# The last residual addition split between VectorE and GpSimd, and the output stored tile by tile

## The diff under test

In the last stage VectorE still makes all eight scaled products, now in five scratch buffers in turn, but adds only the even tiles. GpSimd adds the odd ones, each after its product, and signals them with a semaphore of its own. The store on ScalarE's queue is gone: SyncE, whose queue brought the weights, issues one store per tile as soon as that tile is added, in the order 0 to 7, and waits for the last.

```diff
         root("post_ffn", TX)
-        act.wait_ge(*added["post_ffn", KD - 1])
-        S.dma_start(out.rearrange("k p t -> p k t"), x2).then_inc(*out_stored.tick("all", by=16))
-        act.wait_ge(*out_stored["all"])
...
         feed_forward("up2", 0, SEG_X, "g2", (g2_hi, g2_lo), "conv_ffn2", [2, 1, 0], 0, after_down)
-        add_normed("post_ffn", "post_ffn", None)
+        factor = invert("post_ffn", TX)
+        for k in range(KD):
+            t = scratch[k % 5][:, 0:TX]
+            if k >= 5:
+                dve.wait_ge(*(last_added if k % 2 == 0 else added)["post_ffn", k - 5])
+            V.scalar_tensor_tensor(t, y2[:, k, :], param("post_ffn", k), factor[:, 0:TX], ALU.mult, ALU.mult
+                                   ).then_inc(*normed.tick(("post_ffn", k),
+                                                           bank=("spread", "post_ffn") if k == KD - 1 else None))
+            if k % 2 == 0:
+                dve.wait_ge(*normed["post_ffn", k])
+                V.tensor_tensor(x2[:, k, :], x2[:, k, :], t, ALU.add).then_inc(*added.tick(("post_ffn", k)))
...
     def gpsimd_program():
...
+        for k in range(1, KD, 2):
+            pool.wait_ge(*added["post_mix", k])
+            pool.wait_ge(*normed["post_ffn", k])
+            G.tensor_tensor(x2[:, k, :], x2[:, k, :], scratch[k % 5][:, 0:TX], ALU.add
+                            ).then_inc(*last_added.tick(("post_ffn", k)))
...
     def sync_program():
...
+        for k in range(KD):
+            sp.wait_ge(*(last_added if k % 2 else added)["post_ffn", k])
+            nc.sync.dma_start(out[k], x2[:, k, :]).then_inc(*out_stored.tick(*(["all"] if k == KD - 1 else [k]), by=16))
+        sp.wait_ge(*out_stored["all"])
```

More of the change, by code:

```diff
@@ L384, in build @@
     softened, copied, combined = signal("softened"), signal("copied"), signal("combined")
-    weight_lo = signal("weight_lo")
+    weight_lo, last_added = signal("weight_lo"), signal("last_added")
     banks = Banks(known, signals)
```

## The program it belongs to

```python
def rms_norm(x, w):
    xf = x.astype(jnp.float32)
    y = xf * lax.rsqrt(jnp.mean(xf * xf, axis=-1, keepdims=True) + NORM_EPS)
    return (y * w.astype(jnp.float32)).astype(x.dtype)
...
        u = causal_dwconv(h @ ffn_w_up[l], ffn_conv_w[l], ffn_conv_b[l])
        gate, val = jnp.split(u, 2, axis=-1)
        f = (jax.nn.gelu(gate, approximate=True) * val) @ ffn_w_down[l]
        x = x + rms_norm(f, post_ffn_norm[l])
    return x
```

## Baseline

| | |
|---|---|
| median of three runs | 2978.67 us (2975.98 to 2982.54) |
| the profiled execution | 2974.27 us |
| its span in the trace | 2972.8 us |
| busy: PE / DVE / ACT / POOL | 92% / 38% / 34% / 28% |
| last matmul on the weights starts | 2948.08 us |
| first instruction of the last eight products | 2954.50 us |
| issue of the store | 2965.69 us |

### Profiler output for the unedited kernel

How to read it: one execution, slowest core, us unless ns; L and a number is a source line. 1 busy time by engine, 2 the same in 40 slices (tenths; PEclk the granted TensorE clock), 3 DMA queues, 4 the chain that set the end, 5 groups by cost and what they waited for, 6 DMA issues and landing times.

```text
span 2972.8 us, 34281 instructions
## 1 busy us (share of the span) xinstructions
PE 2733.8 (92%) x14164; PEld 2181.2 (73%) x14164; DVE 1138.2 (38%) x1931; ACT 999.3 (34%) x1527; POOL 834.2 (28%) x359
## 2 busy tenths in 40 slices
PE   5997999999999889999999799986979999799996
PEld 4874878888888755678887676875756888588885
DVE  4785243223223446443223415414465111441323
ACT  3112233223222326443333335522344223443332
POOL 1220222222222220144343332210201444244442
PEclk9997999999999989999999899986979999899998
DMA  6323224223311210022222321121100223122221
GB/s 238 107 85 120 93 100 142 93 100 121 107 63 52 71 50 1 29 85 92 92 99 77 103 76 57 62 78 37 47 12 26 92 96 126 61 86 99 96 87 66
DMA packets 72283, 247.08 MB, mean 83 GB/s; under 512 B 8129, under 2 KB 8641, under 8 KB 72129
## 3 DMA queue, kind: packets, MB, share of 16 engines
q1 hardware_dynamic: 54464, 189.98, 18.9%
q10 hardware_dynamic: 17664, 54.92, 5.3%
HBM read 240.67 MB, written 4.19 MB: 82 GB/s over the span
## 4 chain that ended last, share of the span: by engine, by line
PE 85%; DVE 8%; ACT 4%; DMA 1%; issue 1%; DVEq 0%; ACTq 0%
PE psum L559 22%; PE psum L561 22%; PE psum L560 22%; PE psum L638 2%; PE psum L755 1%; PE psum L589 1%; PE psum L591 1%; PE psum L590 1%; PE psum L775 1%; PE psum L765 1%; PE psum L608 1%; PE psum L602 1%; ACT h_hi L1166 1%; PE psum L603 1%; DVE sq_sum L1736 1%
## 5 line engine op out<-in xcount | busy, mean ns | idle before, releaser
L2418 POOL TENSOR_TENSOR w_lo<-w_raw,w_hi 128x1024 fp32r<-128x1024 f32 (+2 forms) x355 | 834.0, 2353 | 2105.5 <-ACT w_hi L1140 2105.2
L559 PE MATMUL psum<-h_hi,w_hi 128*128 128x512 f32 (+1 forms) x2128 | 799.0, 375 | 8.1 <-DVE psum L1892 8.1
L560 PE MATMUL psum<-h_lo,w_hi 128*128 128x512 f32 (+1 forms) x2128 | 787.9, 370 | 0.0
L561 PE MATMUL psum<-h_hi,w_lo 128*128 128x512 f32 (+1 forms) x2128 | 787.8, 370 | 0.0
L1810 DVE SCALAR_TENSOR_TENSOR scratch<-psum,params,scratch 128x511 f32<-128x511 f32 (+3 forms) x416 | 277.3, 686 | 578.3 <-ACT scratch L1213 534.7
L1140 ACT CAST w_hi<-w_raw 128x1024 fp32r<-128x1024 f32 (+2 forms) x355 | 358.1, 1009 | 359.3 <-PE psum L561 275.6
L559 PEld LDWEIGHTS psum<-h_hi,w_hi 128*128 128x128 f32 x2128 | 401.7, 189 | 98.3 <-issue 12.4
L560 PEld LDWEIGHTS psum<-h_lo,w_hi 128*128 128x128 f32 x2128 | 401.6, 189 | 76.7 <-issue 1.9
L561 PEld LDWEIGHTS psum<-h_hi,w_lo 128*128 128x128 f32 x2128 | 401.2, 189 | 76.2
L559 PE MATMUL psum<-g_hi,w_hi 128*128 128x512 f32 (+1 forms) x704 | 259.4, 368 | 6.6 <-DVE g_lo L1834 6.6
L561 PE MATMUL psum<-g_hi,w_lo 128*128 128x512 f32 (+1 forms) x704 | 258.9, 368 | 0.0
(11 more groups left out here) (345 smaller groups left out, 3245.5 us busy)
## 6 DMA issues: line engine op xcount, KB each, us to landing
w_raw<-in_up SPq DMA_DIRECT2D x132, 512.0 KB, 3.2
mod_ring<-in_mod ACTq DMA_DIRECT2D x80, 512.0 KB, 4.3
w_raw<-in_down SPq DMA_DIRECT2D x48, 512.0 KB, 3.2
w_raw<-in_gate SPq DMA_DIRECT2D x24, 512.0 KB, 3.2
w_raw<-in_in_ab SPq DMA_DIRECT2D x20, 512.0 KB, 3.2
w_raw<-in_down_end SPq DMA_DIRECT2D x24, 384.0 KB, 3.0
mod_first<-in_mod SPq DMA_DIRECT2D x16, 512.0 KB, 15.2
w_raw<-in_xbc SPq DMA_DIRECT2D x16, 512.0 KB, 3.2
```

The source lines that it names most:

```text
L559: T.matmul(to, hi[:, k, :], a_hi, start=k == 0, stop=False)
L560: T.matmul(to, hi[:, k, :], a_lo, start=False, stop=False)
L561: ins = T.matmul(to, lo[:, k, :], a_hi, start=False, stop=k == kt - 1)
L2418: G.tensor_tensor(w_lo[q][:, 0:size], raw[i % NRAW][:, 0:size], f32(w_hi[q][:, 0:size]), ALU.subtract).then_inc(*weight_lo.tick(i))
```

## Timing with the edit

About level: a run takes 0.23% less time than it did.

The kernel with the change took 2969.85 us, the median of nine runs (2966.23 to 2972.54), against 2975.98 us for the kernel before in its nine (2970.9 to 2982.54). The ratio is 0.9977 with a 95% interval of 0.9967 to 0.9987: 0.1 to 0.3% faster, 3.9 to 9.8 us. (It isn't exactly the quotient of the two medians, which is 0.9979.) The forecast was 2972.9 us, between 2969.5 and 2976.5, with "within 0.2%" as the likelier case. The time lies inside that range, near its lower end; the ratio's middle value, 0.23% faster, is on the other side of that edge, and its interval holds the edge.

The account below looks back on a forecast made before the run. The end was taken as one chain without overlap, VectorE's instructions and then the store; about 1.3 us from the additions and 4.5 from the store make 5.8 us off 2978.67: 2972.9 us, 8 times in 10 between 2969.5 and 2976.5.

Parts of the forecast that it names:

- within 0.2%: Whole kernel: the measured time stays within 0.2% of the time before; chance 0.52.
- that edge: Whole kernel: the border between a gain over 0.2% and none, on which the forecast of 2972.9 us sat.
- only the last 256 KB would have to travel behind the last addition: Final store: pieces of that size landed 2.6 us after issue, against 7.1 us for 2 MB; 4.5 us less.
- the cost of the additions left on VectorE: Last stage: VectorE's twelve instructions at 0.70 us take 8.4 us; the last tile is made 1.3 us earlier.
- the landing of the last 256 KB: Kernel end: the last store lands 2.6 us after its issue, plus 0.1 us for the handover.
- no backlog formed in the queue: Store queue: at most 0.9 us per eighth, with tiles every 1.05 us, so no backlog should form.
- the strongest way to a loss: Store queue: eight stores one after another at 2.6 us each need 21 us; about 2983 us measured.
- over 0.2%: Whole kernel: the change makes it faster by over 0.2%; chance 0.43.
- a sum of 0.195%: Whole kernel: the forecast gain of 5.8 us as a share of the measured median of 2978.67 us.

## Review

### Why the prediction was right about the store and wrong about the split

**The main cause of the gain is the store per tile.** The prediction said that only the last 256 KB would have to travel behind the last addition. They do: from the last tile's end to the end of the span it is 2.06 us, where the one store of 2 MB needed 7.14 us. That is 5.1 us, and with the stores alone, all additions left on VectorE, the stretch from the first of the last eight products (`y2 * gain * factor`) to the end fell from 18.3 to 13.3 us, as far as with the whole change (13.44). The store was cut and moved from ScalarE's queue to SyncE's in one step; at the highest rate that the old store reached, 432 GB/s, an uncut one would still need 4.9 us (an estimate), so at least 2.8 us of the gain are the cut's, and the rest isn't separated.

**The failed step is the cost of the additions left on VectorE.** The prediction took the twelve instructions that VectorE keeps at the old mean of 0.70 us, 8.4 us in all, and had the last tile made 1.3 us earlier. The number of instructions fell, but three of the four additions left on VectorE went from 0.69 to 1.26 us. Twelve at 0.70 us and three times 0.57 us more make 10.1; the trace has 9.97 us (2967.00 + 0.73 - 2957.76). GpSimd's last addition comes on top, 0.15 us later and 1.26 us long, and the last tile is made 11.38 us after the start of the first product, where it was 11.16. So the split gave nothing and cost 0.2 us. With GpSimd's additions and the old single store the stretch to the end was 18.55 us, and the whole kernel took 0.9997 of the time of before (0.9986 to 1.0007).

**Why the additions grew:** their two operands were both in SBUF, the memory of all these tensors, while GpSimd was reading and adding in SBUF too; each of VectorE's ended 0.54 to 0.55 us after GpSimd's. With the four products that VectorE adds itself written to PSUM, the memory of TensorE's results, and nothing else different in the work, its additions took 0.69 us beside GpSimd's 1.27 and the stretch was 11.8 us instead of 13.44.

**It could have been read before.** The kernel before has the same pairing in an earlier stage, a multiplication of VectorE with both operands in SBUF beside GpSimd's subtraction of a weight piece. The timeline of that kernel, VectorE and then GpSimd:

```profile
1048.38 0.69 DVE L1975 TENSOR_TENSOR scratch<-psum,sin 128x512 f32<-128x512 f32 x1 [3.99 <-PE psum L736]
1048.99 2.13 DVE L1976 TENSOR_TENSOR scratch<-scratch,cos 128x512 f32<-128x512 f32 x1
```

```profile
1048.17 2.40 POOL L2418 TENSOR_TENSOR w_lo<-w_raw,w_hi 128x1024 fp32r<-128x1024 f32 x1 [5.05 <-ACT w_hi L1140]
```

GpSimd ends at 1050.57 us and the multiplication at 1051.12, 0.55 us later, having taken 2.13 us for a size that takes 0.69. Of the ten multiplications of this line the median is 2.13 us and the shortest, begun while GpSimd was idle, 0.68. The instruction just ahead of it, with one operand in PSUM, ran beside the same GpSimd instruction in 0.69 us. The prediction took VectorE's durations from rows in which GpSimd had nothing to do, and priced the two side by side as if alone. In this pair the two engines work on different tensors, so a shared tensor isn't what it takes.

**A term was mis-sized, to the good side:** the landing of the last 256 KB. The prediction took 2.6 us from weight pieces of that size, which are loads; the stores took 2.0 to 2.1 us, and with the handover 2.06 against the forecast 2.7. So the stretch from the first product to the end lost 1.6 us against the forecast on VectorE and won 0.6 us here, and is 13.44 us where 12.5 was forecast. On the page "DMA: Bandwidth & Descriptors" (section "Anatomy of one DMA — SWDGE (gpsimd) path") the Trainium skill gives about 2.0 us fixed plus the bytes over 436 GB/s, for DMAs issued by GpSimd; that would be an estimate of 2.6 us for this size, and the stores from SyncE's queue here landed sooner.

**Right:** no backlog formed in the queue, so the strongest way to a loss, eight stores one after another at their full latency (2983 us), didn't come. Tiles came two at a time, 0.5 us apart, with such a pair every 2.6 us, and each store landed 2.0 to 2.2 us after its issue, also where the next was under way.

**That the total came close is in part luck.** The medians of nine differ by 6.1 us, where 5.8 was forecast; the interval is 3.9 to 9.8 us, and the traces account for 4.9 us in the changed stretch, which alone would be 0.16%. The forecast was counted down from 2978.67 us, a median of three that lay 2.7 us above the median of nine (2975.98). The start of the changed stretch lay anywhere from 2952.1 us (mean granted TensorE clock 0.949) to 2960.4 us (0.945) in the five profiled executions, all with the same work ahead of it, so what is left over can't be told from that scatter. It is also why the choice between "over 0.2%" and "within 0.2%" could not be settled by a sum of 0.195%: the measured gain of 0.1 to 0.3% doesn't settle it either.

### What to carry to other kernels

A single large store at the end of a kernel leaves the whole transfer behind the last result; cut into the pieces in which the result is made, only one piece's latency stays (7.14 to 2.06 us here for 2 MB in eight, with the queue changed too). Before part of VectorE's elementwise work is given to GpSimd, look where the operands lie: if VectorE's remaining instructions read two operands from SBUF, as these float32 additions did, they don't run beside GpSimd's, and the split can be worth nothing; with one operand in PSUM they ran (0.69 us), and the split brought the 1.5 us that it was meant to. Take a duration for two engines side by side from rows in which both are at work, and look for a pair of that kind elsewhere in the same trace.

### What the runs showed of the hardware

- A VectorE instruction of 128x512 float32 with two SBUF operands took 0.69 us alone, 1.26 us beside a GpSimd addition of 1.26 us, and 2.13 us beside a GpSimd subtraction of 2.40 us. Beside GpSimd it ended 0.54 to 0.56 us after GpSimd's in each of these cases, and GpSimd's own time didn't change (1.26 us beside it and 1.26 us with VectorE done). The blocked time stands in the trace as busy time of VectorE, not as a wait. The Trainium skill says on "SBUF — State Buffer", in "SBUF: two separate sides", that whichever of the two starts first has the ports for the whole instruction; in these rows it was always GpSimd that had started first.
- Where VectorE was first, GpSimd was the one to be held, and not for one instruction alone. In the kernel before, VectorE makes the low parts of a norm's output from two SBUF tensors in sixteen instructions without a pause, 256 and 512 wide in turn. A subtraction of GpSimd that starts among them takes 8.95 us where others of its size take 2.4, and ends 2.3 us after the last of them. VectorE's last fifteen, then GpSimd's:

```profile
380.60 7.89 DVE L1771 SCALAR_TENSOR_TENSOR h_lo<-h_full,mod,h_hi 128x256 fp32r<-128x256 f32 x15
```

```profile
381.81 8.95 POOL L2418 TENSOR_TENSOR w_lo<-w_raw,w_hi 128x1024 fp32r<-128x1024 f32 x1 [22.11 <-ACT w_hi L1140]
```

- Products of VectorE, which read one operand from SBUF and one from PSUM, ran at full speed beside GpSimd: 0.73 to 0.75 us with the result in SBUF or in PSUM.
- The eight stores from SyncE's queue didn't slow VectorE's additions on the same tensor: with all eight additions on VectorE each took 0.69 us. The Trainium skill says in the same section of "SBUF — State Buffer" that engines and DMA don't share ports; the runs agree.
- A 256 KB store landed 2.0 to 2.2 us after its issue (2.0 to 2.4 where, with the products in PSUM, the tiles came faster), a 256 KB load in the same kernel 2.6 us at the median.
